# Nine raw slots and two low slots in place of eight and three

## The chip, the cores and the metric

The kernel runs on all 8 cores of one Trainium2 chip, as one program with different data on each core. The metric is the device time of one execution in microseconds (us), that of the slowest core. No data passes between the cores.

## What is computed

One step of one layer of a decoder, in float32, over 256 prompt positions and 8 short sample sequences of 8 positions. Cut to what matters:

```python
def block(x, ...):
    h = rmsnorm(x, g_mix_pre)
    p = h @ w_in                                  # 2048 x 4352
    # columns of p: pooling groups, short-conv heads, spatial-gating heads
    mix = concat([pool(p_a), short_conv(p_b), sgu(p_c)]) @ w_out    # 2048 x 2048
    x = x + rmsnorm(mix, g_mix_post)
    a = rmsnorm(x, g_ffn_pre) @ ffn_up            # 2048 x 11264
    gate, val = split(a, 2)
    hh = gelu(causal_conv(gate) + cb) * val
    return x + rmsnorm(hh @ ffn_down, g_ffn_post) # 5632 x 2048
```

Each core takes some 33 prompt positions (with halo rows) and one sample sequence, so it has few rows and needs every weight matrix whole. Each core reads all the weights, 182 pieces of 1 MB.

## The kernel before, in words

**Pieces and slots.** The weights come as 182 pieces in one fixed order: w_in 0 to 33, w_out 34 to 49, w_up 50 to 137, w_down 138 to 181. A piece is 128 partitions by 2048 float32 words (8 KB per partition). Each goes through three rings of slots in SBUF, all with slots of 8 KB per partition:

- `raw` (RAW = 8 slots), where the DMA puts it;
- `w_hi` (HI = 4 slots), the piece rounded to the matmul's type, written by ScalarE (ACT, L571);
- `w_lo` (LO = 3 slots), the remainder raw minus w_hi, written by VectorE (DVE, L793).

TensorE (PE) then multiplies the core's rows by both halves, eight matmuls of 512 columns for a piece (L335 for w_hi, L336 for w_lo). The eight pieces 4 to 11 of w_in also serve a second set of rows, by three more matmuls for each pair (L368 to L370).

**What each ring waits for.** These are the lines in which the slot counts stand:

```python
# SyncE, load(p), L288-291: a raw slot is free when the DVE has split its piece
if p >= RAW:
    sp.wait_ge(lo_done, p - RAW + 1)
sp.dma_start(raw[:, p % RAW, :], interleaved(p)).then_inc(landed[p % RAW], 16)
# ACT, split, L569-570: w_hi is free when PE has used piece p - HI
if p >= HI:
    act.wait_ge(piece_used, p - HI + 1)
# DVE, split, L790-793: w_lo is free when PE has used piece p - LO
dve.wait_ge(hi_done, p + 1)
if p >= LO:
    dve.wait_ge(piece_used, p - LO + 1)
```

So piece p is requested when the DVE has split piece p - 8, and the DVE may begin on piece p when PE has used piece p - 3. All loads are issued by one engine, SyncE (SP), in the order of the pieces. The last five pieces (from FINE = 177) are loaded, split and multiplied in four tiles of 128x512 each (L316 to L319, L584, L802), so that the last work begins early.

**The order of the other work.** Each engine has one instruction stream written out by hand, in which the other work stands between the splits. On the DVE: `in_rows` (L850, the projected rows from the accumulator), the factors of the norms, the short convolution (L917 to L926), for every 8 pieces of w_up one `conv(c)` (L1033 to L1052), `h(c)` (L1061) and `h_low(c)` (L1067), and `f_rows` (L952) and `f_gain` (L959) for a block of 512 output columns. On PE: the spatial-gating matmuls (L413, L414) after piece 19, the convolution as matmuls (L423) after piece 27, transposes of the rows, and `turn_gate` and `turn_value` (L503, L512). After piece 49 the output of w_out must be normed, added to x, transposed (L477) and split (`a2_full`, `a2_low`) ahead of piece 50; the DVE's split of piece 52 stands between `a2_full(3)` and `a2_low(2)` (L1017 to L1019), and PE needs `a2_low(q)` for piece 50 + q.

After the last piece come `f_lows`, `f_rows`, the norm, and four stores of y.

Of the kernel before, what the change touches and what calls it, by code (L numbers as in the profile page):

```python
# [74 lines left out]
P_DOWN = P_UP + 2 * NU * KQ  # L75
PIECES = P_DOWN + ND * NU
FINE = PIECES - 5
RAW, HI, LO = 8, 4, 3
GROUP = 4


# [1232 lines left out]
```

## Time and profile before

| What | Value |
|---|---|
| median of 3 runs | 596.65 us (595.78 to 596.81) |
| the profiled execution | 597.85 us |
| its span, core 1 (slowest) | 596.3 us; the cores 594.2 to 596.3 us |
| busy: PE, DVE, ACT | 77%, 82%, 68% of the span |
| DMA moved | 194.60 MB, mean 326 GB/s |
| mean granted TensorE clock | 0.920 to 0.939 by core |

The span is the time from the first to the last instruction of core 1, and the rest of the execution (1.55 us) lies around it. Busy shares are means over all stages. The DMA's share is the mean busy share of the core's 16 DMA engines; the GB/s beside it are what they moved.

### The profile page before, as it was taken

The numbers are of one execution on the slowest core, as the hardware profiler recorded it, in microseconds if no ns is written. First come the engines' busy times: TensorE is split into PE (matmuls) and PEld (weight loads), VectorE is DVE, ScalarE is ACT, GpSimd is POOL, SyncE is SP. The second block draws the span as 40 slices with busy tenths as digits, with TensorE's granted clock in tenths as the row PEclk, the third lists the DMA queues.
The fourth block names the chain that finished last, engine by engine and source line by source line (L and its number), as shares of the span: only waits on it lengthen the run. The fifth ranks groups of instructions, "written<-read, shape, count | busy, mean of one in ns | idle before, by whom it ended". The sixth has DMA issues, their size and how long they took to land.

```text
span 596.3 us, 6530 instructions; the slowest of 8 cores (594.2 to 596.3 us)
## 1 busy us (share of the span) xinstructions
PE 459.4 (77%) x1906; PEld 325.9 (55%) x1906; DVE 487.5 (82%) x469; ACT 403.2 (68%) x318; POOL 10.3 (2%) x27
## 2 busy tenths in 40 slices
PE   4599989898974977978768777697776987766683
PEld 4477857675533655755546455465554645444451
DVE  2765698989889999898888978889888878777785
ACT  4654685858787787766667756666666667666663
POOL 2020000100000000000000000000000000000000
PEclk9969987889995999889899998989989997989897
DMA  8999999999999999999999999999999999999991
GB/s 237 335 342 337 331 325 345 342 343 342 341 319 345 342 343 350 335 322 343 341 344 340 342 319 342 345 342 340 345 321 348 332 348 347 337 330 348 320 263 39
DMA packets 29812, 194.60 MB, mean 326 GB/s; under 512 B 3543, under 2 KB 3591, under 8 KB 7074
## 3 DMA queue, kind: packets, MB, share of 16 engines
q1 hardware_dynamic: 29474, 193.98, 96.5%
q8 instruction: 16, 0.26, 0.2%
q0 software_dynamic: 304, 0.21, 0.1%
q14 instruction: 18, 0.15, 0.1%
HBM read 193.59 MB, written 0.58 MB: 326 GB/s over the span
## 4 chain that ended last, share of the span: by engine, by line
DMA 47%; PE 16%; DVE 14%; ACT 9%; issue 8%; SPq 3%; DVEq 0%; ACTq 0%
DMA raw<-w_up 26%; DMA raw<-w_down 15%; DVE w_lo L793 10%; ACT w_hi L571 7%; PE acc L335 6%; PE acc L336 5%; DMA raw<-w_in 3%; DMA raw<-w_out 3%; SPq L319 3%; PE acc L368 1%; PE acc L369 1%; PE acc L370 1%; DVE f_sum L952 1%; PE tp L385 1%; DVE gate_y L1047 1%
## 5 line engine op out<-in xcount | busy, mean ns | idle before, releaser
L793 DVE TENSOR_TENSOR w_lo<-raw,w_hi 128x2048 fp32r<-128x2048 f32 x177 | 400.8, 2288 | 79.7 <-ACT w_hi L571 54.3
L571 ACT ACTIVATE w_hi<-raw 128x2048 fp32r<-128x2048 f32 x177 | 335.8, 1911 | 129.7 <-DMA raw<-w_up 53.3
L335 PE MATMUL acc<-w_hi,mix 128*112 128x512 f32 x416 | 177.0, 425 | 64.1 <-DVE w_lo L793 62.6
L336 PE MATMUL acc<-w_lo,mix 128*112 128x512 f32 x416 | 170.7, 410 | 0.0
L335 PEld LDWEIGHTS acc<-w_hi,mix 128*112 128x112 f32 x416 | 76.6, 184 | 111.0 <-issue 89.9
L335 PE MATMUL acc<-w_hi,h_st 128*112 128x512 f32 x176 | 76.7, 436 | 32.8 <-DVE w_lo L793 30.6
L336 PEld LDWEIGHTS acc<-w_lo,mix 128*112 128x112 f32 x416 | 77.0, 185 | 21.0
L336 PE MATMUL acc<-w_lo,h_st 128*112 128x512 f32 x176 | 73.5, 418 | 0.0
L335 PE MATMUL acc<-w_hi,a 128*122 128x512 f32 (+1 forms) x144 | 61.2, 429 | 12.0 <-DVE w_lo L793 11.9
L335 PEld LDWEIGHTS acc<-w_hi,h_st 128*112 128x112 f32 x176 | 33.3, 189 | 56.7 <-issue 47.4
L336 PE MATMUL acc<-w_lo,a 128*122 128x512 f32 (+1 forms) x144 | 59.8, 419 | 0.0
L335 PEld LDWEIGHTS acc<-w_hi,a 128*122 128x122 f32 x144 | 29.6, 205 | 22.0 <-issue 15.8
L336 PEld LDWEIGHTS acc<-w_lo,h_st 128*112 128x112 f32 x176 | 33.5, 190 | 9.1
L336 PEld LDWEIGHTS acc<-w_lo,a 128*122 128x122 f32 x144 | 29.7, 207 | 6.0
L1047 DVE SCALAR_TENSOR_TENSOR gate_y<-tp,vecs_sb,gate_y 128x43 f32<-128x43 f32 x88 | 17.0, 256 | 2.3
L719 ACT ACTIVATE gate_sb<-acc,small 112x512 f32<-112x512 f32 x11 | 7.5, 686 | 13.6 <-PE acc L336 11.7
L584 ACT ACTIVATE w_hi<-raw 128x512 fp32r<-128x512 f32 x20 | 12.5, 630 | 4.8 <-DMA raw<-w_down 4.0
L802 DVE TENSOR_TENSOR w_lo<-raw,w_hi 128x512 fp32r<-128x512 f32 x20 | 12.8, 688 | 2.8 <-ACT w_hi L584 2.7
L342 PE MATMUL tp<-ones,sq_m 128*122 128x1 f32 x32 | 6.7, 345 | 8.8 <-ACT sq_m L589 8.8
L503 PEld LDWEIGHTS tp<-consts_sb,gate_sb 112*128 112x128 f32 x88 | 11.5, 191 | 1.1
L512 PEld LDWEIGHTS tp<-consts_sb,val_sb 112*128 112x128 f32 x88 | 11.5, 191 | 1.1
L683 ACT ACTIVATE junk<-f_sum 48x512 f32<-48x512 f32 x8 | 5.0, 626 | 10.0 <-DVE f_sum L952 10.0
(129 smaller groups left out, 249.4 us busy)
## 6 DMA issues: line engine op xcount, KB each, us to landing
raw<-w_up SPq DMA_DIRECT2D x88, 1024.0 KB, 19.5
raw<-w_down SPq DMA_DIRECT2D x39, 1024.0 KB, 20.1
raw<-w_in SPq DMA_DIRECT2D x34, 1024.0 KB, 14.5
raw<-w_out SPq DMA_DIRECT2D x16, 1024.0 KB, 14.4
raw<-w_down SPq DMA_DIRECT2D x20, 256.0 KB, 13.5
xxt<-xx_t SPq DMA_DIRECT2D x1, 640.0 KB, 13.8
vecs_sb<-vecs SPq DMA_DIRECT2D x1, 547.0 KB, 7.0
xt<-x_t SPq DMA_DIRECT2D x1, 464.0 KB, 4.4
```

The lines of the kernel that those rows point to most:

```text
L319: sp.dma_start(raw[:, p % RAW, o], interleaved(p)[:, :, o]).then_inc(tile_landed[tile_of(p, kt)], 16)
L335: pe.matmul(bank, lhs, hi, start=first, stop=False)
L336: return pe.matmul(bank, lhs, lo, start=False, stop=last)
L342: ins = pe.matmul(tp[0][0:SM, 0:1], sq_m[:, k, :], ones[:, 0:1], start=k == 0, stop=k == KD - 1)
L503: ins = pe.matmul(tp[c % 2][:, j * NZ:(j + 1) * NZ], gate_sb[0:SR, c % 2, j * P:(j + 1) * P], consts[0:SR, K_Z:K_Z + NZ], start=True, stop ...
L512: ins = pe.matmul(tp[2 + c % 2][:, j * NR:(j + 1) * NR], val_sb[0:SR, c % 2, j * P:(j + 1) * P], consts[0:SR, K_SUM:K_SUM + NR], start=Tru ...
L571: act.activation(w_hi[:, p % HI, :], raw[:, p % RAW, :], ACT.Copy).then_inc(hi_done, 1)
L584: act.activation(w_hi[:, p % HI, o], raw[:, p % RAW, o], ACT.Copy).then_inc(hi_done, 1)
L719: act.activation(gate_sb[0:SR, c % 2, :], acc[up_bank(c, 0)][0:SR, :], ACT.Copy, scale=small[0:SR, S_R2:S_R2 + 1]).then_inc(gate_out, 1)
L793: dve.tensor_tensor(w_lo[:, p % LO, :], raw[:, p % RAW, :], w_hi[:, p % HI, :].bitcast(F32), ALU.subtract).then_inc(lo_done, 1)
L802: dve.tensor_tensor(w_lo[:, p % LO, o], raw[:, p % RAW, o], w_hi[:, p % HI, o].bitcast(F32), ALU.subtract).then_inc(lo_done, 1)
L1047: ins = dve.scalar_tensor_tensor(out=y, in0=zi, scalar=wi, in1=y, op0=ALU.mult, op1=ALU.add)
```

## The change

```diff
-RAW, HI, LO = 8, 4, 3
+RAW, HI, LO = 9, 4, 2
```

Nothing else is edited. By the lines above, piece p is then requested when the DVE has split piece p - 9, in slot p % 9; the DVE may begin on piece p when PE has used piece p - 2. ACT's waits are as they were. The slots in all are 15 as before, so the SBUF in use is the same and only `hi` and the beginning of `lo` move by 8 KB per partition. The number and size of all instructions stay the same. The initial loads that wait for no split are pieces 0 to 8 (before: 0 to 7).

## Rows read from the trace of the kernel before

**Rows 1.** The page: busy time, DMA share in 40 slices, DMA queue.
```profile
PE 459.4 (77%) x1906; PEld 325.9 (55%) x1906; DVE 487.5 (82%) x469; ACT 403.2 (68%) x318; POOL 10.3 (2%) x27
DMA  8999999999999999999999999999999999999991
```
**Rows 2.** Windows, ACT's busy time with its instructions: window, us, ACT busy, PEclk, DMA share, GB/s.
```profile
35.00:70.00 35.00, 18.58 (x14) 0.92 0.99 340
70.00:110.00 40.00, 30.11 (x25) 0.87 1.00 332
180.00:200.00 20.00, 14.95 (x24) 0.66 0.99 341
240.00:340.00 100.00, 68.16 (x49) 0.96 1.00 338
440.00:545.00 105.00, 69.88 (x49) 0.93 1.00 340
560.00:575.00 15.00, 12.20 (x14) 0.89 0.99 294
575.00:585.00 10.00, 6.51 (x11) 0.83 0.55 170
```
**Rows 3.** Loads by L290 in two stretches: issue ns, first to last issue; issue to landing.
```profile
L290 SPq DMA_DIRECT2D raw<-w_in x5: 534/535/536, 77.7 to 89.7; - x5
DMA to landing us min/median/max: 12.1/13.1/13.4
...
L290 SPq DMA_DIRECT2D raw<-w_up x66: 534/535/536, 200.8 to 398.4; - x66
DMA to landing us min/median/max: 13.8/19.5/21.2
```
**Rows 4.** Waits of the whole span: us in total, times, longest.
```profile
DVE w_lo L793 <- ACT w_hi L571: 54.3, 71, 1.7
ACT w_hi L571 <- DMA raw<-w_up: 53.3, 54, 1.8
DVE w_lo L793 <- PE acc L370: 14.9, 8, 4.3
DVE w_lo L793 <- PE acc L336: 10.0, 11, 2.1
```
**Rows 5.** Timeline of the DVE: start, us, what, idle before.
```profile
52.54 2.29 DVE L793 TENSOR_TENSOR w_lo<-raw,w_hi 128x2048 fp32r<-128x2048 f32 x1 [2.34 <-PE acc L370]
...
93.13 4.49 DVE L793 TENSOR_TENSOR w_lo<-raw,w_hi 128x2048 fp32r<-128x2048 f32 x2
100.34 2.29 DVE L793 TENSOR_TENSOR w_lo<-raw,w_hi 128x2048 fp32r<-128x2048 f32 x1 [2.06 <-PE acc L336]
...
189.69 2.28 DVE L793 TENSOR_TENSOR w_lo<-raw,w_hi 128x2048 fp32r<-128x2048 f32 x1
```
**Rows 6.** Timeline of PE, by matmul: start, us, what.
```profile
188.85 0.77 PE L335 MATMUL acc<-w_hi,mix 128*112 128x512 f32 x1
192.40 0.63 PE L335 MATMUL acc<-w_hi,mix 128*112 128x512 f32 x1
...
563.30 0.74 PE L335 MATMUL acc<-w_hi,h_st 128*112 128x512 f32 x1 [3.66 <-DVE w_lo L793]
566.50 0.40 PE L335 MATMUL acc<-w_hi,h_st 128*112 128x512 f32 x1
568.36 0.39 PE L335 MATMUL acc<-w_hi,h_st 128*112 128x512 f32 x1
```
**Rows 7.** Timeline of the DVE at the end.
```profile
560.86 8.95 DVE L793 TENSOR_TENSOR w_lo<-raw,w_hi 128x2048 fp32r<-128x2048 f32 x4 [0.87 <-ACT w_hi L571]
577.87 2.05 DVE L802 TENSOR_TENSOR w_lo<-raw,w_hi 128x512 fp32r<-128x512 f32 x3 [1.85 <-ACT w_hi L584]
```
**Rows 8.** Timeline of ACT at the end.
```profile
580.02 4.50 ACT L584 ACTIVATE w_hi<-raw 128x512 fp32r<-128x512 f32 x7 [0.89 <-DMA raw<-w_down]
```
**Rows 9.** The 20 tile loads by L319: issue ns min/median/max, first and last issue.
```profile
L319 SPq DMA_DIRECT2D raw<-w_down x20: 534/788/3323, 548.6 to 572.0; - x20
```

## The prediction

> **What bounds the kernel now.** I read the page first, then the DMA by windows, then how long a load takes from issue to landing, then the waits, and last the timelines of the stretches where an engine other than the DMA is late. On the page the DVE is the busiest engine at 82%, so it does not bound the whole; the DMA row has a 9 in 38 of 40 slices [rows 1]. The windows say the same more sharply: from 35 us to 545 us the 16 DMA engines are busy 0.99 to 1.00 of the time and move 332 to 341 GB/s, whether PE is behind (35 to 70 us), the DVE is (70 to 110 us), PE is idle (180 to 200 us) or all engines wait (240 to 545 us) [rows 2]. A piece is 1.05 MB, which is 3.09 us at 339 GB/s. All other engines have less: a split by the DVE is 2.29 us [rows 5], 2.24 back to back (8.95 for four) [rows 7], and PE takes 1.86 us from the first matmul of a piece to the first of the next, 566.50 to 568.36 [rows 6].
>
> The loads say how far from starving the queue is. A load lands 19.5 us (median) after its issue in the long middle stretch, and at least 12.1 us in the worst stretch [rows 3] (75 to 90 us). Of these, 3.1 are its own transfer, so the queue still held 16.4 us of earlier work in the middle and 9.0 us at its thinnest. So the queue's depth varies between some 4 and 6.5 pieces while the rate stays the same [rows 2, 3]. The end is therefore set by the time at which the last byte lands, plus what follows it.
>
> **The change part by part.**
>
> *The ninth raw slot.* Where the DMA sets the pace, the DVE splits a piece 4 to 5 us after it lands, so a slot comes back in step with the landings, and a ninth slot adds one piece to the queue: the load lands some 19.5 + 3.1 = 22.6 us after issue instead of 19.5. The rate is that of a saturated queue, 339 GB/s with 4 pieces and with 6.5, so this is worth 0. Its bounds: the windows differ by 9 GB/s (332 to 341) with no order by depth; 1 GB/s over the 510 us of this stretch would be 1.5 us. I take 0, the row nearest, and keep -1.5 to +1.5.
>
> Here a row invites another reading. ACT waits 53.3 us in 54 waits for loads of w_up, and the DVE 54.3 us for ACT [rows 4]; the same gap of about 1 us comes with every piece. The Trainium skill, Perfetto Trace Analysis, Optimization Strategy, says that the same gap repeating on the engine that should be saturated can mean too few buffers for the next tile. By this rule a ninth slot would close gaps; that result is the first rival below. The row on the DMA share (1.00 in the same stretch [rows 2]) speaks against it: the gaps are on the wrong engines, and the saturated one has none.
>
> *The third low slot taken away.* The DVE may start on piece p only when PE has used p - 2. A loop is then closed: split of p, PE on p, split of p + 2. It costs 2.29 + 1.86 + about 0.3 for two hand-overs (0.15 from 563.15, the end of the first split [rows 7], to 563.30 [rows 6]) = 4.45 us for two pieces, 2.2 each against the DMA's 3.09. On a TensorE granted the lower clock (1.2 GHz; starts 188.85 and 192.40, 3.55 us for a piece [rows 6]) it is 6.1 for two, 3.07 each: still just inside 3.09. So in the regular stretches the wait costs nothing, and the DMA hides it.
>
> *Where PE is late.* PE works 4.6 us per piece on pieces 4 to 7, and the DVE waits for it already (idle for 2.34 us before a split of 2.29 at 52.54 [rows 5]). There, the DVE splits piece k when PE ends k - 3 now and k - 2 afterwards, and the load of p comes at the split of p - 8 now and p - 9 afterwards: in both kernels when PE has ended p - 11, since 8 + 3 = 9 + 2. The issue of the loads does not move at all. PE does not wait either, as 2.29 is less than 4.6.
>
> *The serial places.* After piece 19 PE does the spatial-gating matmuls and only then piece 20. Now the DVE has done splits 21 and 22 (93.13 to 97.62) and then the rows of the chunk before it waits for piece 20, until 100.34 [rows 5]. With two slots split 22 waits for that instead: it runs from 100.3 to 102.6, the rows follow until 103.4, and split 23 ends at 105.7 instead of 102.63. That is 3.1 us more for the split, and behind it are queued all later DVE work and thus PE. The load it releases is freed one piece earlier by the ninth slot: split 22 at 102.6 releases load 31, as split 23 at 102.63 did. The queue is as thin as it was, not thinner. The convolution matmuls after piece 27 are the same case. After piece 49 the split of piece 52 started at 189.69 [rows 5] and would now wait until PE has used piece 50, which at the low clock is 188.85 to about 192.4 [rows 6]: 2.7 us, and `a2_low(2)`, `a2_low(3)`, the second norm and PE's piece 52 are behind it. Again the ninth slot gives 3.1 us back to the queue. Even with no such return, and the three places summed, 3.1 + 3.1 + 2.7 = 8.9 us is less than the 9.0 us in the queue; with it, 12.1 us are there. So the DMA runs dry nowhere: 0. The upper bound is in the second rival.
>
> *The end.* The 20 tile loads are issued from 548.6 on, and SP is held in some of them (median 788 ns, up to 3323 ns, where a load of a whole piece has 534) [rows 3, 9], that is by room in the queue and not by a slot. With nine slots the first comes some 3 us earlier, is held longer, and the last is issued when it was. The tiles move at 294 GB/s in 560 to 575 us [rows 2] with the DMA busy 0.99, so an earlier issue gives nothing there: 0, with a lower bound of -3 (if the 5.24 MB of tiles ran at 339 instead of 294 GB/s, 15.5 instead of 17.8 us, plus what the 0.55 share of 575 to 585 us hides).
>
> For LO = 2, the backlog after `f_rows(2)`: the four splits 173 to 176 start at 560.86 and run without a gap [rows 7]. PE's first piece of these is at the low clock for a while (563.30 to 566.7, the next at 566.50, then 568.36 [rows 6]). With two slots split 175 waits for that first piece: 566.7 instead of 565.3, +1.4 us, and the later ones carry it plus a few hand-overs, 1.6 us in all. Ahead of tile 10 (577.87) the DVE sat idle for 1.85 us, waiting for ACT and the DMA [rows 7]. 1.6 fits in 1.85: 0, with little room. The last seven tiles are then ACT's, in one run from 580.02 to 584.52 [rows 8], and the end follows as before. Bounds: 0 to +1.5.
>
> *The sum.* Span 596.3 + 0 (ninth slot) + 0 (low slot) + 0 (end) = 596.3 and, with the 1.55 us around it, 597.85 for the profiled execution. It stood 1.2 us above the median of the runs, 596.65. I forecast 596.7 for the median of the changed kernel, own range 595.4 to 598.2.
>
> **The rivals.**
>
> *A. A deeper queue is faster.* The 16 DMA engines do not finish together: in 575 to 585 us the mean share falls to 0.55 before the last lands [rows 2]. If single engines run dry now and then with eight slots, which a mean share of 0.99 to 1.00 hides to within 1%, one more piece evens them out. At most 1% of 510 us is 5 us; a third of it, and up to 1 us in the tiles, gives 594.3. Against it: depth 4 and depth 6.5 have the same rate. This is also the time that the rule of repeated gaps leads to.
>
> *B. The serial places drain the queue.* It decides when the delays that overlap before the DMA-paced stretches make up for them exceed 12.1 us. For it: between 75 and 150 us the DVE has hardly a gap, the landing time stays at 12 to 14 us and nothing is caught up; the places are five rather than three with the two turns of rows at pieces 32 and 38. Five places at 3.1 are 15.5 us: 3.4 us above it, so 600.1. Against it: the pairing of each delay with the ninth slot.
>
> *C. The end is late.* The 1.6 us grow above 1.85 us, for instance if TensorE keeps the lower clock for one piece more (1.6 us more, since 3.5 - 1.86), and the last tiles move by 1.35 us: 598.1.
>
> **How the numbers follow.** A measurement of this kernel can tell a change of 0.2%, 1.2 us. The forecast (no change) has 0.62, A 0.14, B 0.10, C 0.14. Within the forecast's case 0.04 fall on the faster and 0.04 on the slower side by chance of the three zeros; C lands in half of its cases inside 1.2 us, A in 0.02 and B in 0.01. Faster: 0.04 + 0.12 = 0.16. Slower: 0.04 + 0.09 + 0.07 = 0.20. Same: 0.64. The range 594.7 to 599.0 takes in C, the nearer half of A and the lower part of B.
>
> **What would show it.** Right: DMA share 0.99 to 1.00 and 332 to 341 GB/s in the same windows, landing time of the middle loads 22 to 23 us, at least 9 us in the worst stretch, and more waits of the DVE for PE (14.9 + 10.0 us now [rows 4], perhaps 45). The row of L793 would idle more and the span not. Wrong: a window between 60 and 210 us with a DMA share under 0.97 (B), a higher GB/s in the middle (A), or the idle time before tile 10 gone and the last tile run of ACT later than 580.0 by more than 1 us with the same last load (C). If issues of L290 exceed 0.54 us in the middle, the queue is full and the ninth slot has nothing to fill.

## The result and the profile after

| | before | nine raw, two low |
|---|---|---|
| median of 16 runs | 596.22 us (595.14 to 597.41) | 598.66 us (596.7 to 604.04) |
| ratio, comparable runs | | 1.0046, 95% interval 1.0028 to 1.0064 |
| the profiled execution | 597.85 us | 596.7 us |
| spans of its cores | 594.2 to 596.3 us | 592.8 to 594.9 us |

The kernel became slower by 2.4 us, and above all uneven: its runs spread over 7 us, those of before over 2. The two longest of its executions, 604.0 us each, had one die at a granted TensorE clock of 0.77 to 0.85, and without them the highest is 601.7 and the median 598.3. The profiled execution is the fastest of its 16. So its trace shows how the kernel works now, but not the loss; what is lost in the longer executions had to come from the experiments.

The page after, with its DMA row and the costliest row of the DVE:

```profile
PE 464.0 (78%) x1906; PEld 323.6 (54%) x1906; DVE 486.6 (82%) x469; ACT 398.3 (67%) x318; POOL 12.1 (2%) x27
DMA  8999999999999999999999999999999999999991
L793 DVE TENSOR_TENSOR w_lo<-raw,w_hi 128x2048 fp32r<-128x2048 f32 x177 | 401.3, 2288 | 84.4 <-PE acc L336 37.4
```

Against [rows 1], the busy times and the DMA's row hardly differ. The windows of its slowest core, 7 (window, us, ACT busy, PEclk, DMA share, GB/s), answer to [rows 2]:

```profile
200.00:210.00 10.00, 5.36 (x6) 1.00 0.97 292
240.00:340.00 100.00, 68.09 (x51) 0.86 1.00 342
440.00:545.00 105.00, 70.29 (x49) 0.97 1.00 340
560.00:575.00 15.00, 12.53 (x14) 0.89 0.96 281
```

The rate is the old one in the long stretches. New is the first row: in 200 to 210 us the DMA moves 292 GB/s with a share of 0.97. The loads (issues by L290, then us from issue to landing) answer to [rows 3]:

```profile
L290 SPq DMA_DIRECT2D raw<-w_up x3: 535/535/536, 181.0 to 187.8; - x3
DMA to landing us min/median/max: 17.2/17.6/17.8
...
L290 SPq DMA_DIRECT2D raw<-w_up x6: 534/535/535, 200.8 to 214.4; - x6
DMA to landing us min/median/max: 6.7/7.9/10.8
...
L290 SPq DMA_DIRECT2D raw<-w_up x34: 534/535/536, 241.0 to 339.3; - x34
DMA to landing us min/median/max: 9.9/12.6/15.5
```

In the kernel before, core 1, the same place:

```profile
L290 SPq DMA_DIRECT2D raw<-w_up x4: 534/535/535, 182.1 to 198.6; - x4
DMA to landing us min/median/max: 12.1/13.3/19.5
```

After, no load is issued between 187.8 and 200.8 us, and the first after that finds only 3.6 us of work ahead of it (6.7 less its own 3.1). Then the queue of this core does not fill again for 140 us: 12.6 us in the median from 240 to 340 us, where before it was 19.5 over 200 to 400 us [rows 3]. From 400 us on it stands at 21.6 to 22.8 us, the depth that the ninth slot was to give. The cores differ in this: from 240 to 340 us the median is 12.3 on core 0 and 14.8 on core 3, but 17.6 to 20.4 on the other five.

The waits after, of the whole span (us, times, longest), answer to [rows 4]:

```profile
ACT gate_sb L719 <- PE acc L336: 45.4, 10, 6.4
DVE w_lo L793 <- PE acc L336: 37.4, 34, 5.3
DVE w_lo L793 <- PE acc L370: 16.2, 8, 6.2
ACT w_hi L571 <- DMA raw<-w_up: 11.7, 15, 1.4
```

The DVE's waits for PE went from 24.9 (14.9 + 10.0) to 53.6 us (37.4 + 16.2), ACT's for loads of w_up from 53.3 to 11.7. ACT waits less for the DMA because the loads it needs have long landed: the engines are behind in this stage, not the DMA.

### The profile page after: what moved, and what is told of

Read it like the earlier page. It is cut to its first block, busy times and chain, and to the rows that moved or that the text cites. A ratio compares the mean times of both kernels' runs of the same rounds, so it can differ in the third digit from the quotient of the medians.

```text
span 594.9 us, 6530 instructions; the slowest of 8 cores (592.8 to 594.9 us)
## 1 busy us (share of the span) xinstructions
PE 464.0 (78%) x1906; PEld 323.6 (54%) x1906; DVE 486.6 (82%) x469; ACT 398.3 (67%) x318; POOL 12.1 (2%) x27
## 4 chain that ended last, share of the span: by engine, by line
PE 38%; DVE 25%; DMA 18%; issue 11%; ACT 6%; SPq 1%; DVEq 1%; ACTq 0%
DVE w_lo L793 17%; PE acc L335 17%; DMA raw<-w_down 15%; PE acc L336 14%; ACT w_hi L571 5%; DMA raw<-w_in 3%; DVE gate_y L1047 3%; DVE gate_y L1045 2%; PE tp L512 1%; PE acc L370 1%; PE acc L368 1%; PE acc L369 1%; DVE f_sum L952 1%; PE tp L461 1%; DVE p_sb L850 1%
## 5 line engine op out<-in xcount | busy, mean ns | idle before, releaser
L793 DVE TENSOR_TENSOR w_lo<-raw,w_hi 128x2048 fp32r<-128x2048 f32 x177 | 401.3, 2288 | 84.4 <-PE acc L336 37.4
L571 ACT ACTIVATE w_hi<-raw 128x2048 fp32r<-128x2048 f32 x177 | 332.3, 1907 | 69.2 <-DMA raw<-w_down 32.6
L335 PE MATMUL acc<-w_hi,mix 128*112 128x512 f32 x416 | 182.1, 438 | 50.8 <-DVE w_lo L793 48.8
L336 PE MATMUL acc<-w_lo,mix 128*112 128x512 f32 x416 | 174.8, 420 | 0.0
L335 PEld LDWEIGHTS acc<-w_hi,mix 128*112 128x112 f32 x416 | 79.4, 191 | 99.6 <-issue 77.6
L335 PE MATMUL acc<-w_hi,h_st 128*112 128x512 f32 x176 | 75.0, 426 | 33.9 <-DVE w_lo L793 33.3
L336 PEld LDWEIGHTS acc<-w_lo,mix 128*112 128x112 f32 x416 | 79.5, 191 | 21.8
L336 PE MATMUL acc<-w_lo,h_st 128*112 128x512 f32 x176 | 71.8, 408 | 0.0
L336 PEld LDWEIGHTS acc<-w_lo,h_st 128*112 128x112 f32 x176 | 32.3, 183 | 7.9
L726 ACT ACTIVATE val_sb<-acc,small 112x512 f32<-112x512 f32 x11 | 7.5, 686 | 11.3 <-PE acc L336 11.3
L584 ACT ACTIVATE w_hi<-raw 128x512 fp32r<-128x512 f32 x20 | 12.3, 629 | 3.6 <-DMA raw<-w_down 3.1
L683 ACT ACTIVATE junk<-f_sum 48x512 f32<-48x512 f32 x8 | 5.0, 630 | 11.1 <-DVE f_sum L952 11.1
L608 ACT ACTIVATE half<-acc,small 58x512 f32<-58x512 f32 (+1 forms) x9 | 6.0, 662 | 9.4 <-PE acc L336 5.2
## 6 DMA issues: line engine op xcount, KB each, us to landing
raw<-w_out SPq DMA_DIRECT2D x16, 1024.0 KB, 12.3
raw<-w_down SPq DMA_DIRECT2D x20, 256.0 KB, 12.3
```

What stands on the lines that cost most here:

```text
L335: pe.matmul(bank, lhs, hi, start=first, stop=False)
L336: return pe.matmul(bank, lhs, lo, start=False, stop=last)
L571: act.activation(w_hi[:, p % HI, :], raw[:, p % RAW, :], ACT.Copy).then_inc(hi_done, 1)
L584: act.activation(w_hi[:, p % HI, o], raw[:, p % RAW, o], ACT.Copy).then_inc(hi_done, 1)
L608: act.activation(half[0:NM, i % 2, 0:cols], acc[i % 2][LOW:SM, 0:cols], ACT.Copy, scale=small[LOW:SM, M_X + 3:M_X + 4]).then_inc(low_out, 1)
L726: act.activation(val_sb[0:SR, c % 2, :], acc[up_bank(c, 1)][0:SR, :], ACT.Copy, scale=small[0:SR, S_R2:S_R2 + 1]).then_inc(val_out, 1)
```

## Why the queue does not fill: a conv in the w_up stage

The timeline of the DVE after, from the end of the conv of a chunk on:

```profile
270.04 0.17 DVE L1052 TENSOR_TENSOR gate_y<-gate_y,corr 128x8 f32<-128x8 f32 x1
270.22 4.49 DVE L793 TENSOR_TENSOR w_lo<-raw,w_hi 128x2048 fp32r<-128x2048 f32 x2
276.49 2.29 DVE L793 TENSOR_TENSOR w_lo<-raw,w_hi 128x2048 fp32r<-128x2048 f32 x1 [1.78 <-PE acc L336]
279.29 2.29 DVE L793 TENSOR_TENSOR w_lo<-raw,w_hi 128x2048 fp32r<-128x2048 f32 x1 [0.50 <-PE acc L336]
282.01 2.29 DVE L793 TENSOR_TENSOR w_lo<-raw,w_hi 128x2048 fp32r<-128x2048 f32 x1 [0.19 <-PE acc L336]
```

The same place on PE, by matmul:

```profile
272.66 0.74 PE L335 MATMUL acc<-w_hi,mix 128*112 128x512 f32 x1 [3.26 <-DVE w_lo L793]
...
274.48 0.63 PE L335 MATMUL acc<-w_hi,mix 128*112 128x512 f32 x1
276.18 0.63 PE L335 MATMUL acc<-w_hi,mix 128*112 128x512 f32 x1
```

And in the kernel before, at such a place:

```profile
308.89 0.17 DVE L1052 TENSOR_TENSOR gate_y<-gate_y,corr 128x8 f32<-128x8 f32 x1
309.42 8.90 DVE L793 TENSOR_TENSOR w_lo<-raw,w_hi 128x2048 fp32r<-128x2048 f32 x4 [0.36 <-ACT w_hi L571]
```

The conv of a chunk (the causal convolution of the gate, once every 8 pieces) holds the DVE for some 3 us, in which it splits nothing. PE uses up what is split and stands idle for 3.26 us; the next piece then runs at the lower clock of the two, 1.2 GHz (eight matmuls from 272.66 to 276.18, 3.5 us, where a piece at the higher clock is 1.86 [rows 6]). With three low slots the DVE runs on through four splits in 8.90 us. With two it has to stop after the second until that slow piece is used: 1.78 + 0.50 + 0.19 = 2.5 us lost in this chunk of eight pieces. A chunk is 24.7 us of DMA (8 x 3.09). The DVE's work in it is 8 x 2.24 + 3.1 + about 0.9 (`h`, `h_low` and hand-overs) = 21.9 us. With three slots and no wait it gains 2.8 us on the DMA per chunk and refills the queue; with two and the whole wait it gains 0.3 us and the queue stays nearly where the norm left it (a median of 11 us to landing behind the first conv, 13 behind the fifth).

This is how cores 0 and 7 run: 2.3 to 2.7 us of waits for PE in each of the first five chunks. Core 3 has 2.4 in three of them. On the other five cores a chunk has 0.2 to 1.7 us, and their queue is back by some 310 us. The kernel before is not free of such waits either: 0 to 1.4 us a chunk in the same stretch.

## The experiments

The ratios are to the kernel before in runs of the same set; its median was 597.59 us in the first set and 605.21 us in the other two. In the last two sets the DMA moved 332 to 339 GB/s from 240 to 340 us, by core, in the first 338 to 344, so only ratios are compared. A slower DMA gives the engines more time for a piece, so losses may be smaller there; that was argued and not tested. The first set is e1 to e4, the second e5 to e8, the third e9 to e12. The changed kernel itself was run in a set of its own (beside 596.22 us) and in the second (e6).

**e1: the low slot taken away alone** (`RAW, HI, LO = 8, 4, 2`).

> RAW 8, LO 2: the third low slot taken away alone, without the ninth raw slot. Theory 1 (the missing low slot makes the DVE wait for PE after each conv of the w_up stage, the backlog is not caught up and the load queue thins until it sometimes runs dry; the ninth raw slot repays part of it): slower than the changed kernel, 599 to 604 us, loads of 200 to 400 us land in a median of 10 us or less, DVE waits for PE by 50 us or more. Theory 2 (the ninth raw slot itself disturbs the DMA or the cores, the low slot is harmless): the time of before, 596 us, loads land in 19 us as before. Theory 3 (both parts harmless, the difference is chance between days of measurement): 596 us.

Measured: 602.18 us (598.59 to 610.01), ratio 1.0077 (1.0046 to 1.0107). This execution shows what the one of the changed kernel did not. Its slowest core, 4 (span 604.7 us), in windows as above:

```profile
35.00:545.00 510.00, 345.37 (x267) 0.93 0.99 335
100.00:120.00 20.00, 14.10 (x8) 0.93 0.95 309
200.00:210.00 10.00, 6.35 (x6) 0.97 0.61 205
210.00:220.00 10.00, 7.83 (x6) 1.00 0.98 285
```

Its loads in the 15 us from 200 on:

```profile
L290 SPq DMA_DIRECT2D raw<-w_up x5: 535/535/536, 202.5 to 213.2; - x5
DMA to landing us min/median/max: 5.1/7.3/10.0
```

The kernel before, core 1, same windows:

```profile
35.00:545.00 510.00, 353.42 (x270) 0.93 1.00 339
200.00:210.00 10.00, 7.87 (x6) 1.00 1.01 351
```

The DMA is idle for 39% of 200 to 210 us. Its share is under one already at 100 to 120 us (0.95), behind the spatial-gating matmuls. How much this costs is read from the whole stretch, as single windows of 20 us differ by themselves (317 to 347 GB/s in the kernel before): 4 GB/s less over 510 us are 2.0 MB, some 6 us. The last tile lands at 588.4 us (issued at 580.0, 8.4 us to landing), in the kernel before at 583.8 (572.0 [rows 9] and 11.8): 4.6 us later. The core is 8.4 us longer than before's slowest, so the other 3.8 us come after the last landing. There the DVE is behind:

```profile
576.75 4.49 DVE L793 TENSOR_TENSOR w_lo<-raw,w_hi 128x2048 fp32r<-128x2048 f32 x2 [1.47 <-PE acc L336]
581.44 12.13 DVE L802 TENSOR_TENSOR w_lo<-raw,w_hi 128x512 fp32r<-128x512 f32 x20 [0.20 <-PE acc L336]
```

It does all 20 tiles in one run and ends them 5.2 us after the last landing, at 593.6; in the kernel before 1.5 us after it. So one core shows two losses, a dry queue and a late end. The expected median landing time of 10 us or less was not met (14 to 18 us by core over 200 to 400 us): the queue recovers there, after it has been dry. That differs from core 7 of the changed kernel: on core 4 here the waits for PE in a chunk are 0.2 to 1.6 us up to 310 us.

**e2: the ninth raw slot alone.** There is no SBUF for 16 slots, but the upper 8 KB of `p` is free once the last rows are turned. So the ninth slot serves from piece 50 on (`NINTH`); the lines that pick a piece's slot are left out here.

```diff
+    raw_8 = sb("raw_8", [P, PIECE], "p", IN_W - PIECE)
...
-                if p >= RAW:
-                    sp.wait_ge(lo_done, p - RAW + 1)
+                if p > NINTH:
+                    sp.wait_ge(lo_done, p - RAW)
+                elif p == NINTH:
+                    sp.wait_ge(u_mm, 1)
+                elif p >= RAW:
+                    sp.wait_ge(lo_done, p - RAW + 1)
```

> LO 3 as before and a ninth raw slot from piece 50 on (it lies in the upper part of p, which is free by then). Theory 1: 596 us, within 0.2% of before, loads of the w_up stage land in 22 to 23 us instead of 19.5, and the rate stays at 337 to 342 GB/s. Theory 2: slower by 2 us or more, with the spread of the changed kernel (597 to 604). Rival A of the prediction (a deeper queue is faster): 594 to 595 us.

Measured: 597.29 us, ratio 0.9989 (0.9980 to 0.9998). Core 7, loads from 240 to 400 us (their issue stands in L305 here), and the window of 240 to 340:

```profile
L305 SPq DMA_DIRECT2D raw<-w_up x53: 534/535/536, 241.0 to 398.6; - x53
DMA to landing us min/median/max: 19.5/22.3/25.0
```

```profile
240.00:340.00 100.00, 79.63 (x337) 56.85 (x335) 89.03 (x99) 67.32 (x49) 0.00 (x0) 0.93 1.00 341
```

(This row has all engines' busy times before clock, share and GB/s.) The queue is as deep as forecast and the rate is unchanged. The ninth slot gives about 0.1% (0.2% at the end of the interval), too little to call a gain, and does no harm. The loss belongs to the low slot. Before piece 50 the ninth slot was not tried alone.

**e3: the changed kernel with splits between the taps of conv.**

```diff
                     step(ins)
+                    if i < 2:
+                        split(gate_end(c) + 7 + i, gate_end(c) + 7 + i)
...
                 conv(c)
-                at_piece = gate_end(c) + 7
+                at_piece = gate_end(c) + 9
```

> The changed kernel (9, 4, 2) with the conv of each w_up chunk taken apart: one split of the DVE after the first tap and one after the second, so PE gets pieces during the conv. Theory 1: the DVE's waits for PE shrink by 15 us or more, loads land in 20 us or more, 595.5 to 596.5 us with a spread under 2 us. Theory 2: no change, 598 to 599 us.

Measured: 598.04 us (597.0 to 607.3), ratio 1.0001 (0.9989 to 1.0013). In the trace of its slowest core (4, span 596.8 us) loads of 240 to 340 us take 19.9 us in the median, against 12.6 after (by core 19.7 to 22.4 against 12.3 to 20.4), and the DVE's waits for PE fell from 53.6 to 34.7 (19.9 + 14.8):

```profile
DVE w_lo L793 <- PE acc L336: 19.9, 13, 4.3
DVE w_lo L793 <- PE acc L370: 14.8, 8, 4.8
```

TensorE's granted clock rose too, to 0.951 to 0.962 by core from 0.916 to 0.939. With this order two low slots cost nothing that these runs can tell. The ratio met the expectation; the median in us did not, being bound to this set (before 597.59), and the spread of its comparable runs, 597.0 to 599.6 us, was not under 2 us.

This does not fit a loss that lies in the dry queue alone. The new order acts from the first conv on, which begins at 213 us or later; ahead of it all is as in the changed kernel (23.5 to 31.4 us of waits for PE by core up to 200 us, there 24.6 to 32.3), and on core 6 loads still land 7.7 us after issue at 200 us. The waits at the end are still there too, 0.7 to 2.4 us. The slow refilling is gone (and the granted clock is higher), and the time is that of the kernel before. So the refilling seems to be the part without which the two others cost little. Against a firmer word stands that the changed kernel was measured in another set.

**e4: the same order on the kernel before** (8, 4, 3).

> The same reordering on the kernel before (8, 4, 3). All theories: the DMA sets the end already, so 596 us, within 0.2% of before; loads land in 19 to 20 us. If it is faster by over 0.2%, the DMA does run dry somewhere in the kernel before.

Measured: 597.61 us, ratio 0.9998 (0.9985 to 1.0011). Nothing to gain, and a clock of 0.939 to 0.961 in place of 0.920 to 0.939 on its own buys nothing: PE did not set the end.

**e5: the slot taken from raw instead** (`RAW, HI, LO = 7, 4, 3`).

> RAW 7, LO 3: 14 slots as in eight-two, but the slot is taken from raw. Identity of the prediction (where PE is late only RAW + LO counts): the time of eight-two, 602 us. Theory 1 (the low slot also makes the DVE wait for PE in the catch-up after the norm, the raw slot does not): clearly faster than eight-two, 597.5 to 599 us; loads of 180 to 210 us land in 9 us at least, the middle in 16.5 us (19.5 - 3.1), DVE waits for PE as before (25 us or less).

Measured: 605.34 us against 605.21, ratio 1.0005 (0.9990 to 1.0020). Eight-two costs 0.47% in the next set (e11), where the kernel before has the same median, and 0.77% in the first (e1). Both have ten slots in raw and low together, so what counts is not the sum. On core 4 loads land at least 9.3 us after issue from 180 to 200 us and the queue is back at 15 to 18 us from 245 us on. Kept is the DVE's freedom to run ahead of PE: it waits for PE for 24.6 us here (13.1 + 11.5), as before.

**e6: the changed kernel again.**

> The changed kernel once more, for its time beside the same runs of before and for a second profile. 0.3 to 0.6% slower than before. If the profiled execution is one of the longer ones (over 598 us), theory 1 expects on its slowest core a stretch between 195 and 215 us with a DMA share under 0.95 and loads landing 5 to 6 us after issue; theory 2 (the DMA stays fed and something after it is late) expects a share of 0.99 or more there and the loss in the end.

Measured: 605.70 us (604.2 to 610.9), ratio 1.0022 (1.0002 to 1.0042). The loss is smaller here, beside the slower DMA. The profiled execution has one late core (7, 606.0 us; the others 601.0 to 603.1). Its share in 195 to 215 us is 0.98 at 322 GB/s with landings from 8.6 us, so there was no idle DMA of the size of e1: the expectation of a share under 0.95 was not met. What that core does show is at the end:

```profile
572.17 4.49 DVE L793 TENSOR_TENSOR w_lo<-raw,w_hi 128x2048 fp32r<-128x2048 f32 x2 [0.87 <-ACT w_hi L571]
578.14 4.49 DVE L793 TENSOR_TENSOR w_lo<-raw,w_hi 128x2048 fp32r<-128x2048 f32 x2 [1.48 <-PE acc L336]
582.84 12.13 DVE L802 TENSOR_TENSOR w_lo<-raw,w_hi 128x512 fp32r<-128x512 f32 x20 [0.21 <-PE acc L336]
```

The four last whole splits are broken by a wait for PE of 1.48 us, another of 0.21 follows, and then the DVE does all 20 tiles without a gap: on this core the DVE, not the DMA, sets the end. The last tile lands at 590.5 us (582.5 and 8.0), 0.1 us behind core 6, and the span ends 15.5 us after it, where all cores of the kernel before take 12.5 to 13.1. In [rows 7] the four ran in one and the tiles had a gap of 1.85 us to give. This is rival C's mechanism. The waits are there in the profile after as well, though its end still follows the last landing by 12.5 us:

```profile
561.33 4.49 DVE L793 TENSOR_TENSOR w_lo<-raw,w_hi 128x2048 fp32r<-128x2048 f32 x2 [0.87 <-ACT w_hi L571]
566.52 2.29 DVE L793 TENSOR_TENSOR w_lo<-raw,w_hi 128x2048 fp32r<-128x2048 f32 x1 [0.70 <-PE acc L336]
569.36 2.29 DVE L793 TENSOR_TENSOR w_lo<-raw,w_hi 128x2048 fp32r<-128x2048 f32 x1 [0.55 <-PE acc L336]
571.57 12.39 DVE L802 TENSOR_TENSOR w_lo<-raw,w_hi 128x512 fp32r<-128x512 f32 x20
```

**e7: the changed kernel with one tap of conv** (`for i in range(1)` in `conv`).

> The changed kernel (9, 4, 2) with two of the three taps of each conv of the w_up stage left out (8 DVE instructions of 0.21 us a chunk; y is not the reference's). Theory 1: what keeps the changed kernel from refilling its queue is the DVE's time for conv together with PE's pause in it; the queue is refilled by 260 us (20 us and more to landing), but the dry place at 200 us lies before the first conv and stays: 597 to 598 us, loads at 200 us land in 6 to 8 us. If instead all of the loss came from the w_up stage: the time of before.

Measured: 605.48 us, ratio 1.0006 (0.9992 to 1.0020), beside 1.0022 for e6 in the same set. On its slowest core loads of 240 to 340 us land 23.5 us after issue, where e6 has 13.6:

```profile
L290 SPq DMA_DIRECT2D raw<-w_up x33: 534/535/536, 240.5 to 338.6; - x33
DMA to landing us min/median/max: 20.4/23.5/25.6
```

So the time of conv does hold back the refilling. It is 23.2 to 23.6 us on all cores, in e6 13.6 to 22.4. On time the two intervals overlap. The slowest core was not thin at 200 us (12.0 us at least); cores 4 and 5 were, with 7.8 and 7.6, as expected of the place ahead of the first conv.

**e8: two low slots' waits for the pieces under 50 only** (three slots present, raw eight).

```diff
                     if p >= LO:
-                        dve.wait_ge(piece_used, p - LO + 1)
+                        dve.wait_ge(piece_used, p - (2 if p < P_UP else LO) + 1)
```

> RAW 8, LO 3, but for pieces under 50 (w_in, w_out) the DVE waits as with two low slots; slots and later waits are those of before. Theory 1a (the queue is thinned in the w_in stage by the serial places and runs dry when the norm comes on top): at least half of the loss of eight-two, 598.5 to 600 us, loads land in 9 to 13 us at 105 to 150 us and in about 8 us at 200 us. Theory 1b (the norm and the w_up stage do it): within 0.1% of before.

Measured: 605.39 us (604.3 to 613.4), ratio 0.9995 (0.9985 to 1.0005). Theory 1a falls as a cause by itself. The queue is indeed thinned (core 6: 10.3 to 11.7 us to landing from 135 to 150 us; core 2: 6.7 us at 200 us), but it does not run dry: the DMA share in 195 to 215 us is 0.98 to 1.01 on all cores.

**e9 and e10: the same, up to piece 170, and from piece 171 on.** The condition in the same line is `p < P_DOWN + 33`, and `p >= P_DOWN + 33` with the tiles' wait likewise.

> RAW 8, LO 3, but for pieces under 171 the DVE waits as with two low slots; the last 11 pieces are as before. Two theories by now, for two places. B (the load queue runs dry after the norm, 195 to 215 us): nearly all the loss of eight-two is here, 0.5 to 0.8% slower than before. C (the DVE waits for PE among the last splits and tiles, 1.2 to 2.4 us, and has no slack to take it): under 0.2% slower.

> RAW 8, LO 3, but from piece 171 on the DVE waits as with two low slots; all before that is as before. B: within 0.1% of before. C: 0.15 to 0.4% slower (1 to 2 us); in the profile DVE waits for PE of 1.2 us or more between the last f_gain but one and the last tile, where before has 0.0 to 0.2, and less waiting for ACT there.

**e11: eight and two again, beside them.**

> RAW 8, LO 2 again, as the anchor for the two before it on this chip. 0.5 to 0.8% slower than before if this chip's DMA moves some 340 GB/s in the middle, 0.1 to 0.5% slower if it moves 335 (the engines then have more time for each piece). If the losses of strict-to-170 and strict-tail add up to it, the two places are all there is.

Measured: e9 1.0014 (0.9996 to 1.0031), e10 1.0006 (0.9992 to 1.0020), e11 1.0047 (1.0025 to 1.0068). The traces show both mechanisms where they were looked for. e9's core 1 has a DMA share of 0.84 in 195 to 215 us, all cores of e10 0.99 or 1.00:

```profile
195.00:215.00 20.00, 14.01 (x20) 0.86 0.84 275
```

In e10 seven of eight cores wait 1.2 to 1.6 us for PE between the last `f_gain` but one and the last tile, and its slowest (2, 605.0 us) then has its 20 tiles in one run:

```profile
577.13 4.50 DVE L793 TENSOR_TENSOR w_lo<-raw,w_hi 128x2048 fp32r<-128x2048 f32 x2 [1.64 <-PE acc L336]
581.82 12.13 DVE L802 TENSOR_TENSOR w_lo<-raw,w_hi 128x512 fp32r<-128x512 f32 x20 [0.20 <-ACT w_hi L584]
```

Its last tile lands at 589.5 us (581.9 and 7.6), and the span ends 15.5 us after it. A late end can have another source as well: e9's slowest core (5, 604.3 us) ends 13.9 us after its last landing with no wait of the DVE for PE there; its last matmuls run at the lower clock (0.63 us each).

In time neither part alone is clear of no change, and their sum (0.20%) is under e11's 0.47%, though the intervals are wide enough to hold either. Both expectations of a clear winner failed. A loss that only the combination makes is plausible, and core 4 of e1 has both, but that one makes the other was not shown.

**e12: three low slots, the ninth raw slot from piece 50 on, and the order of e3.**

> Three low slots, the ninth raw slot from piece 50 on, and the splits between the taps of conv. Expected: 0.1 to 0.2% faster than before at best, as the ninth slot alone (0.9989); the DMA sets the end. Every theory expects no more; over 0.3% faster would mean that the DMA's rate depends on the queue's depth after all.

Measured: 605.27 us, ratio 1.0002 (0.9991 to 1.0013). No version here beats the kernel before by what can be told.

## Why the prediction was right or wrong

The time, 598.66 us, lies in the range, but the forecast was no change, and the kernel lost 2.4 us, twice what can be told from none. The likeliest case was wrong, and that the range holds the time is luck as far as the sum goes: it was drawn wide for rival C (598.1) and a part of B.

- *The DMA sets the end, and the queue's depth does not set its rate*: right, but for the late ends of e1, e6 and e10. e2 and e5 have 22 and some 17 us to landing in the middle and the rate and time of the kernel before. Rival A (a deeper queue is faster) falls, and with it the reading of the repeated 1 us gaps as too few buffers (the Trainium skill, Perfetto Trace Analysis, Optimization Strategy): in e2 one buffer more changed the time by 0.1%. One reading was loose: in 180 to 200 us PE is idle up to 186 us and busy for 13.6 us in all.
- *"In the regular stretches the wait costs nothing"*: this step failed. The loop of split and matmuls was priced for a stretch of pieces only, 2.2 us at the higher clock and 3.07 at the lower. The conv of each chunk was left out, though it holds the DVE 3 us, empties PE's two pieces and puts the next at the lower clock. What it costs is 2.3 to 2.7 us a chunk on cores 0 and 7, nearly all of the 2.8 by which the DVE outruns the DMA, and 0.2 to 1.7 on five others. The sum in which a stall is free as long as a piece takes under 3.09 us is right for a queue that is full; for one that has to be refilled the surplus is what counts. So "landing time of the middle loads 22 to 23 us" became 12.6 on the slowest core (12.3 to 20.4 by core), and the DVE's waits for PE 53.6 instead of 45.
- *The serial places, "So the DMA runs dry nowhere: 0"*: failed in its margin. The fall at the norm is from 17.8 to 6.7 us, 11.1, where before it is from 19.5 to 12.1, 7.4: 3.7 more, against the forecast 2.7. But the queue came to it at 17.8 us instead of 22.6 (19.5 and the 3.1 of the ninth slot), as the delays after pieces 19 and 27 were not made up before it. The 9.0 us in the queue were also those of one core: on core 0 of the kernel before loads of 75 to 105 us land after 10.7 us at least, not 12.1. In the changed kernel the thin queue still moved 292 GB/s; dry it was seen only with eight and two (e1, e9, e11). Rival B named this mechanism and had 0.10; its price of 3.4 us lies between the 2.4 measured for the change and the 4.6 of e1.
- *Where PE is late only the sum of both slot counts matters*: failed as a rule for the kernel. It holds where each split waits for PE in both kernels; e5 against e11 (1.0005 and 1.0047 with ten slots each, in two sets with the same median before) shows that a low slot is worth more than a raw one.
- *The end, "1.6 fits in 1.85: 0, with little room"*: the size was right, the zero too narrow. The waits for PE are 1.25 to 2.4 us by core after, and on cores with no slack for ACT the DVE sets the end, some 3 us late (e1, e6, e10). How the 2.4 us divide among the serial places, the slow refilling and the end is open: e9 and e10 don't separate it, and e3 and e7 only point to the refilling.
- *The ninth slot is worth 0*: right beside three low slots, 0.9989. Beside two low slots it seems to be worth something: 1.0077 without it (e1) against 1.0046 with it, and 1.0047 (e11) against 1.0022 (e6), in neither case clear of the intervals.

## What to carry to other kernels

Before a slot is taken from a ring between two engines, price the loop over it with everything that stands in the streams between two uses, not for the regular stretch alone: the work that pauses one engine also lowered the other's clock here (PE idle for 3.26 us, then 3.5 us for a piece in place of 1.86). A queue that was never empty says only that it was deep enough so far; compare how much it falls at each serial place with how fast it is refilled, since both change together. And a producer's free room ahead of its consumer is not exchangeable for room behind it, even when the sum of slots is the same.

## What had not been expected of the hardware

Cores of one execution, with the same work and no data between them, differed by 11 us with eight raw and two low slots (e1: 593.3 to 604.7 us, against 594.2 to 596.3 in the profiled execution of the kernel before). The shortest of them ended 0.9 us before the shortest of before, so the metric, that of the slowest core, gets the spread and not the mean. And the kernel before took 596.2 to 597.6 us in two sets of runs and 605.2 in the others; the traces of the first two have 338 to 344 GB/s by core from 240 to 340 us, those of the others 332 to 339.
